# Recurrence of an RWKV-7 mixer: record loads moved from ScalarE's DMA queue to SyncE's, modulation weights from SyncE's to GpSimd's

**Profile.** One profiled execution on the slowest core, in us unless ns is written; L12 is line 12 of the kernel. 1 busy time (PEld: TensorE's weight loads), 2 busy tenths in 40 slices (PEclk: granted clock), 3 DMA queues, 4 the chain that ended last, 5 costly groups with the idle time before them and its releaser, 6 DMA issues. The chain is left out here.

```text
span 2508.8 us, 31875 instructions
## 1 busy us (share of the span) xinstructions
PE 2206.3 (88%) x12624; PEld 1183.6 (47%) x12624; DVE 875.9 (35%) x1846; ACT 446.1 (18%) x891; POOL 224.0 (9%) x435
## 2 busy tenths in 40 slices
PE   5698999989889866559898999999979899999996
PEld 1143444344434633335686444444358754444433
DVE  2024444678767961224212122222231112222212
ACT  2122222122211132223002111111020111111100
POOL 1102223332210001112000000000000000000000
PEclk9599999999889988879899999999989999999998
DMA  9728999988378538774934999999933379999994
GB/s 351 308 71 330 374 365 358 382 338 324 143 256 326 230 109 287 260 259 164 369 134 185 416 421 421 421 421 421 421 153 134 134 291 421 422 421 421 421 421 199
DMA packets 131295, 771.76 MB, mean 308 GB/s; under 512 B 34944, under 2 KB 41072, under 8 KB 44640
## 3 DMA queue, kind: packets, MB, share of 16 engines
q1 hardware_dynamic: 104128, 705.20, 70.0%
q0 software_dynamic: 8272, 34.55, 4.0%
q10 hardware_dynamic: 18768, 30.21, 3.5%
HBM read 727.18 MB, written 42.73 MB: 307 GB/s over the span
## 5 line engine op out<-in xcount | busy, mean ns | idle before, releaser
L2023 PE MATMUL p_gu<-ring,hg 128*64 128x512 f32 x2048 | 449.1, 596 | 5.8 <-DMA ring<-in_experts 5.8
L490 PE MATMUL p_in<-arena 128*128 128x512 f32 (+1 forms) x896 | 352.5, 543 | 11.2 <-DVE rkv L786 8.4
L2023 PEld LDWEIGHTS p_gu<-ring,hg 128*64 128x64 f32 x2048 | 145.2, 137 | 286.7 <-issue 286.5
L490 PEld LDWEIGHTS p_in<-arena 128*128 128x128 f32 x896 | 168.3, 194 | 201.8 <-issue 188.1
L2044 PE MATMUL p_d<-ring,uT 128*64 128x512 f32 x1024 | 226.6, 595 | 1.9 <-ACT uT L2108 1.9
L457 PE MATMUL p_mod<-arena,scol 128*32 128x512 f32 x1088 | 159.6, 672 | 47.7 <-DMA arena<-in_mod_w 23.8
L2238 DVE TENSOR_TENSOR act_g<-act_g,p_gu 64x512 f32<-64x512 f32 x32 | 22.1, 691 | 452.9 <-ACT act_g L2121 452.9
L2060 PE MATMUL p_x<-comb,mixT 128*128 128x256 f32 x512 | 127.6, 392 | 12.2 <-DVE x L2224 5.9
L2044 PEld LDWEIGHTS p_d<-ring,uT 128*64 128x64 f32 x1024 | 71.9, 137 | 137.8 <-issue 134.0
L1999 PEld LDWEIGHTS p_x<-mixT,htok 128*128 128x128 f32 x1024 | 120.2, 196 | 13.7 <-issue 11.4
L1999 PE MATMUL p_x<-mixT,htok 128*128 128x128 f32 x1024 | 123.2, 282 | 2.1 <-DVE mixT L2202 2.1
(11 more groups left out here) (362 smaller groups left out, 2138.1 us busy)
## 6 DMA issues: line engine op xcount, KB each, us to landing
ring<-in_experts SPq DMA_DIRECT2D x384, 1024.0 KB, 18.5
arena<-in_mod_w SPq DMA_DIRECT2D x160, 1024.0 KB, 7.8
arena<-in_w_in SPq DMA_DIRECT2D x38, 1024.0 KB, 7.2
mod_ring_rc<-in_mod_w SPq DMA_DIRECT2D x32, 1024.0 KB, 5.5
ring<-in_w_out SPq DMA_DIRECT2D x16, 1024.0 KB, 26.3
ring<-in_f_out SPq DMA_DIRECT2D x16, 1024.0 KB, 26.8
scratch_rec<-rec POOLq DMA_DIRECT2D x7, 2180.0 KB, 13.9
rec_rc<-scratch_rec ACTq DMA_DIRECT2D x4, 3592.0 KB, 20.3
```

Of the source, the lines that this page charges most:

```text
L490: mm = pe.matmul(p_in[:, bank, 0:cols.stop - cols.start], wring[:, slot, k * P:(k + 1) * P], hT[:, k, cols], start=k == 0, stop=k == KT - 1)
L2023: mm = pe.matmul(p_gu[side * C:side * C + C, j % 2, :], hg[:, (j // 2) % 2, k, (j % 2) * CAP:(j % 2 + 1) * CAP], w[side][:, kk * NB:(kk + ...
```

**Starting point.**

| | us |
|---|---|
| median of 3 runs | 2508.59 (2506.46 to 2509.68) |
| profiled execution | 2510.39 |
| its span | 2508.8 |
| busy PE / VectorE / ScalarE / GpSimd | 2206.3 / 875.9 / 446.1 / 224.0 |
| recurrence in the trace, about | 944 to 1190 |

**Task.**

```python
def wkv7_scan(s0, r, w, k, v, a, b, reverse):
    def step(s, inp):
        r_t, w_t, k_t, v_t, a_t, b_t = inp
        sa = jnp.einsum('bhij,bhj->bhi', s, a_t)
        s = s * w_t[:, :, None, :] + sa[..., None] * b_t[:, :, None, :] + v_t[..., None] * k_t[:, :, None, :]
        return s, jnp.einsum('bhij,bhj->bhi', s, r_t)
    ...
# reference():
for l in range(DEPTH):
    m_lat = (s_lat @ mod_w[l] + mod_b[l])[:, None, :]      # (2048) x (2048, 12288)
    sh1, sc1, gt1, sh2, sc2, gt2 = jnp.split(m_lat, 6, axis=-1)
    ...
```

**Change tried.** The record loads of the next round are issued by SyncE's stream, at the start of a round ahead of the bonus load, and no longer by ScalarE's. The quarters of the modulation weights are issued by GpSimd's stream: three ahead of its first work, then one after the value copies of each step from step 1 on. The conditions for each load are the same as before; the inverse loads stay with ScalarE.

```diff
         @block.sync
         def _(sp):
-            def mod_quarter(n):
-                wait(sp, mod_used, n - 2)
-                sp.dma_start(mr[:, n % 3, :], d["mod_w"][MOD_AT + n // 4, n % 4]).then_inc(mod_full[n % 3], 16)
-
-            for n in range(3):
-                mod_quarter(n)
             for rd in range(4):
+                if rd < 3:
+                    for g in range(2):
+                        load_record(sp, *ROUNDS[rd + 1], g)
                 if rd:
                     wait(sp, gated, rd - 1)
                     sp.dma_start(bonus[:].rearrange("p h two t -> p h (two t)"),
                                  d["rec"][2 * rd - 2:2 * rd, :, BONUS_AT:REC_LEN].rearrange("h p n -> p h n")
                                  ).then_inc(bonus_in, 16)
-                for n in range(rd * 8 + 3, min(rd * 8 + 11, 32)):
-                    mod_quarter(n)
 
         @block.gpsimd
         def _(pool):
@@
+            def mod_quarter(n):
+                wait(pool, mod_used, n - 2)
+                pool.dma_start(mr[:, n % 3, :], d["mod_w"][MOD_AT + n // 4, n % 4]).then_inc(mod_full[n % 3], 16)
+
+            for n in range(3):
+                mod_quarter(n)
             link(pool.memset(turn[:], 0.0))
@@
                 for i in range(8):
                     for g in range(2):
                         place(n, s, i, g)
+                    step = (n * 2 + s) * 8 + i
+                    if 1 <= step and step + 2 < 4 * RECUR_MODS:
+                        mod_quarter(step + 2)
 
         @block.scalar
@@
-            for g in range(2):
-                load_record(act, *ROUNDS[1], g)
             for n, s in ROUNDS:
@@
-                    if i == 0 and 0 < rd < 3:
-                        for g in range(2):
-                            load_record(act, *ROUNDS[rd + 1], g)
                     if i == 1 and rd + 1 < 4:
                         for g in range(2):
                             load_inverse(act, *ROUNDS[rd + 1], g)
```

**Outcome.**

| | before | after |
|---|---|---|
| median, us | 2507.53 (4 runs) | 2493.06 (4 runs, 2491.56 to 2494.81) |
| profiled execution, us | 2510.39 | 2494.34 |
| its span, us | 2508.8 | 2492.7 |

The account below looks back on a forecast made before the run. The chain through PE, ScalarE and VectorE was taken to pace the recurrence, held up by ScalarE's inverse-load issues. Gains of 4 + 15 + 15 = 34 us in rounds 0, 1 and 2 gave 2475 us, range 2455 to 2492.

Parts of the forecast that it names:

- where the time was: Recurrence: ScalarE stands still three times issuing inverse loads, 75.1 us in all, nearly all of it on the path.
- the term for an earlier start: Recurrence, rounds 1 and 2: SyncE issues the records near 1007.7 us in round 1, gaining 12 us a round.
- the term for not standing behind the records: Recurrence, rounds 1 and 2: inverse loads no longer queue behind the records on ScalarE, gaining 2 to 3 us a round.
- round 0: Recurrence, round 0: the records start no earlier, and a gain of 4 us was counted.
- GpSimd's cost: GpSimd's stream: three modulation loads ahead of its first work cost 1.7 us, mostly hidden; the others fall in idle time.
- The rival: Recurrence: three queues share full engines, ScalarE held as before, PE waits about 4 us more a round: 2520 us; slower 0.03.

**Why the prediction had the direction right and the size wrong.**

The kernel became 14.5 us faster, from 2507.5 to 2493.1 us; forecast were 34 us, 2475, with 2492 as the upper end.

**Main cause of what was measured.** SyncE issues the record loads of rounds 1 and 2 at the start of the round, 10.7 us earlier than ScalarE did in round 1 (1009.1 instead of 1019.8 us). They fill a prelude, the first 13 us of the round, in which the DMA engines had been 44% busy; they are 94% busy now. ScalarE issues the inverse loads behind this prelude, and while it issues them it can't compute (a hold); with less record traffic left, the holds of rounds 1 and 2 became 6.9 and 7.7 us shorter. With the earlier start taken back, the records still in SyncE's queue, the kernel took 2507.3 us, as before (ratio 1.0004, 0.9994 to 1.0013).

**Right: where the time was.** ScalarE's stream was held by its own DMA issues, and PE behind it. "Nearly all" of the 75.1 us of holds on the path was too much, though: before, PE waited 56.1 us for ScalarE's evictions, 9.3 us of it in round 0 and 23 to 24 us in each of rounds 1 and 2. The price of that hold was shown by giving the inverse loads to SyncE as well: the kernel took 2461.1 us, 31.9 us less than with the change, near the 31.3 us that PE had still waited for ScalarE's evictions.

**Wrong: the term for an earlier start.** The prediction counted 12 us for it in each of rounds 1 and 2, as though each microsecond of earlier start took one from the hold. The start itself is 10.7 us earlier, not 12: the 1007.7 us that it was reckoned from were the bonus load's issue, and the records went out only at 1009.1 us. Above all, what came off the hold was the engine time that the earlier start filled. In the first 13 us of round 1 the DMA share rose from 0.44 to 0.94, 13 x 0.50 = 6.5 us, and in round 2 from 0.43 to 0.98, 7.2 us. Measured were 6.9 us less hold in round 1 (27.19 to 20.34 us) and 7.7 us in round 2 (27.82 to 20.12 us), and rounds shorter by 6.8 and 7.5 us. The prediction had quoted that these engines were 38% busy, but did not use it in the sum.

**Wrong: the term for not standing behind the records.** 2 to 3 us a round were counted; no such gain showed. With the records in SyncE's queue but issued at the old moment, the holds were 29.0 and 29.3 us, against 27.2 and 27.8 us with the records ahead of the inverse loads in ScalarE's queue, and the time was that of before. The bonus load (512 KB) was held back in the same edit; by an estimate from the hold's 376 GB/s it is 1.4 us of each of these holds, and with that taken off they are 27.6 and 27.9 us, still no shorter. Another queue is not another set of engines. In the hold of round 1 of the changed kernel, GpSimd's queue took 41.4%, SyncE's 38.2% and ScalarE's inverse pieces 23.4% of the engines' time. How long ScalarE is held by these pieces depends on what else is in flight. Cut the records down and the last seven issues of a round took 7.0 us instead of 20.3; cut the weights too and they took 5.3. The Trainium skill, "DMA: Bandwidth & Descriptors", section "Queues, rings and completion order", says that each DMA engine goes round the queues for which it has work, a packet at a time. By that rule the inverse pieces stay slow as long as the other two queues have work. The three shares agree in so far as all three queues were served within one hold; by what turns, no run here shows.

**Wrong: round 0.** 4 us were counted and 0.1 came. The records start no earlier there. The hold became 3.4 us shorter, but it began 3.2 us later, because PE had started 1.9 us late and its first products ran slower. The DMA engines were full from the stage's first load until the hold ended, before (0.96, then 1.04) and after (0.96, then 1.11). ScalarE was free again at 983.1 instead of 983.3 us. That the full engines are the reason is read from these windows; no run changed round 0's traffic. The kernel with the weights alone moved had the same in round 0: a hold of 15.6 us that began later and ended no earlier.

**Right: GpSimd's cost.** Three issues ahead of its first work made PE start 1.9 us later (1.7 had been counted), hidden under the wait for the first weights and the hold. With the weights alone moved the kernel took 2508.3 us, ratio 1.001 (0.9999 to 1.0021).

**The sum again.** The engine time filled in rounds 1 and 2 and nothing for the rest give 6.5 + 7.2 = 13.7 us where the prediction had 34; measured are 14.5. This price was worked out from the traces behind the result, and was not tried on another change.

**The rival.** The prediction's way to no gain was three queues on full engines, with ScalarE held by its own small pieces and PE waiting for late weights. The sharing is what took away more than half of the forecast, but "held as long as before" did not come true: with the earlier start the holds fell from 27 to 20 us. The late weights came in part and without a price: PE's waits for them rose from 9.9 to 13.4 us in all, and the wait of 3.1 us in round 1 lies inside a hold that ends at 1043.8 us anyway.

**What stays open.** How many pieces ScalarE can have in its queue before an issue blocks was not measured. Round 0 is also less even than the others: counted from the stage's first load, its hold ended after 39.1 us both before and in the kernel after, 40.3 us with the weights alone moved, and in a kernel that is the same up to there (the one with the late records) after 34.6 us. So the nothing found for round 0 is known to some 4 us only.

**What to carry to other kernels.**

When the trace shows an engine idle before "issue", look at which loads its stream is issuing, and give these to a stream that computes nothing. Here that was worth 31.9 us, while moving the large loads ahead of them gained only about as much engine time as it filled. Where the DMA engines are full afterwards, price an earlier start by the stretch ahead of the hold times the rise in DMA share, not by how much earlier it is; that came within 0.5 us of the shorter hold in the two rounds here. Moving a load to another queue at the same moment gained nothing here, where the engines were full. Look also at what then stands behind the moved load in its new queue: here the bonus load landed 29 us after its issue and no longer 6.6 us.

**What the runs showed of the hardware.**

- Eight loads of 128 KB in pieces of 256 bytes held the issuing engine 5.3 us for the last seven with neither weights nor records beside them (DMA share 0.62), 7.0 us beside modulation weights, 20 us beside records and weights, and 29 us with both records issued 3 us ahead of them.
- A large load on another queue slowed them no less than one in the same queue: holds of 29.0 us and 27.2 us in round 1, and kernels of the same time (2507.3 and 2507.5 us). The Trainium skill, "DMA: Bandwidth & Descriptors", section "Issuing engines are not separate DMA queues", says that loads of all three issuing engines run on the same 16 engines, and that issuing from several saves only the time of the issuing stream, usually small. The first agrees with the 29.0 us. The second was not small here: this stream's time was 31.9 us on the path.
- The idle wait of 4.5 us ahead of the recurrence's first products, instead of 2.5, was followed, in all five traces that have it, by a lower granted clock, and the same four products took 3.32 instead of 1.98 us. Windows over these products, before (first row) and after (second row):

```profile
945.30:947.30 2.00, 1.96 (x6) 0.72 (x6) 0.00 (x0) 0.60 (x1) 0.06 (x1) 1.00 0.87 316
```

```profile
947.20:950.60 3.40, 3.35 (x6) 1.07 (x8) 0.00 (x0) 0.60 (x1) 0.57 (x2) 0.58 0.84 358
```

The granted clock was 1.00, the level of 2.4 GHz, in the first and 0.58 in the second, most of it at the level of 1.2 GHz. A delay of 1.9 us had grown to 3.5 us when the first step began; the hold that followed hid it.
